# Split weight rows in units, expert down weights in 8 KB runs, and routing weights in two rounded parts

### Which function is being tuned?

```python
def swiglu(x, norm_g, w_gate, w_up, w_down):
    h = rms_norm(x, norm_g)
    return (jax.nn.silu(h @ w_gate) * (h @ w_up)) @ w_down      # 1024 -> 2816 -> 1024

p_lat = h_lat @ w_in                                            # token mixer, 1024 wide inputs
p_ctx = h_ctx @ w_in

def swiglu_2(h, w_gu, w_down):                                  # each expert: 1024 -> 2 x 256, 256 -> 1024
    gate, up = jnp.split(h @ w_gu, 2, axis=-1)
    return (jax.nn.silu(gate) * up) @ w_down                    # times the token's routing weight, summed over its 8 experts
```

### What was edited?

- Units: a list (`headed`) of 19 units keeps two plain float32 rows at their start. The other 28 split units have none: all their rows go in chunks. The buffer of rounded weights becomes a ring of three chunks (it had three fixed places), and ScalarE and VectorE split the first two chunks of the next unit before they take the results of the present one.
- Units' weights come in two transfers, the first four rows and the rest, the first of them released by a chunk of the slot's last user, not by its end. The split of the hidden activations for the down product is done in three parts, two of them during the gate and up units.
- Experts' down weights are laid out so that each partition reads 8 KB in one run (two rows of 4 KB before); to match, the gate's silu and its product read and write the hidden columns even ones first.
- Routing weights are written as a rounded part and a rest; prepare takes 6 columns of rounded operands in place of 3 of float32, and VectorE adds the two parts.

The diff, cut to its core:

```diff
-WHOLE, STEP = 2, 2
+STEP, RING, HEAD, FRONT = 2, 3, 2, 4
...
+        headed = [(name, j) for name in ("w_in", "w_ck", "w_cv", "w_out", "w_cq", "w_co") for j in range(6)]
+        headed += [("ctx", 3), ("gate_up", 0), ("lat", LAT_UNITS[0])]
...
-            u.whole = kd if split is None else WHOLE
-            for c in range(u.whole, kd, STEP):
+            u.head = kd if split is None else HEAD if name in headed else 0
+            for c in range(u.head, kd, STEP):
                 chunks += 1
-                u.chunks[c] = chunks, by_chunk.get(c)
-                by_chunk[c] = u
+                place = chunks % RING
+                u.chunks[c] = Chunk(chunks, place * STEP, by_place.get(place))
...
 def sync_unit(k, sp, name):
-    u = k.units[name]
+    u, S = k.units[name], k.S
+    if u.before is not None:
+        sp.wait_ge(*(u.before.chunks[FRONT - STEP].done if u.before.chunks else u.before.done))
+    for place, view in u.loads:
+        sp.e.dma_start(place(k.slots[u.slot])[:, 0:u.front], view[:, 0:u.front]).then_inc(S[f"front{u.slot}_landed"].sem, 16)
     if u.before is not None:
         sp.wait_ge(*u.before.done)
     for place, view in u.loads:
-        sp.e.dma_start(place(k.slots[u.slot]), view).then_inc(k.S[f"weights{u.slot}_landed"].sem, 16)
+        sp.e.dma_start(place(k.slots[u.slot])[:, u.front:], view[:, u.front:]).then_inc(S[f"back{u.slot}_landed"].sem, 16)
 
 
...
-    down_v = k.a["w_expert_down_2"][0].rearrange("e (k p) c -> e p k c", p=P)
+    down_v = k.a["w_expert_down_2"][0].rearrange("e (p k) c -> e p (k c)", p=P)
...
-        sp.e.dma_start(k.down[s][:, 2 * own:2 * own + 2, :], down_v[bass.ds(e, 1)].rearrange("n p k c -> p (n k) c")).then_inc(
+        sp.e.dma_start(k.down[s][:, 2 * own:2 * own + 2, :].rearrange("p k c -> p (k c)"),
+                       down_v[bass.ds(e, 1)].rearrange("n p c -> p (n c)")).then_inc(
             S[f"expert_down{s}_landed"].sem, 16)
...
+def tensor_unit(k, pe, name, left, middle=None):
+    u = k.units[name]
+    if u.head:
+        tensor_head(k, pe, name, left)
+        if middle is not None:
+            middle()
+    for c in u.chunks:
+        tensor_chunk(k, pe, name, c, left)
+        if c == 0 and middle is not None:
+            middle()
+def tensor_open(k, pe, u, t):
+    b = 2 * u.slot + t
+    if u.start:
+        x = k.open[b] = k.use((u.name, t), b)
+        pe.wait_ge(k.emptied[b], x.n - 1)
+    k.uses[u.name, t] = k.open[b]
+    return k.bank[b]
+def tensor_head(k, pe, name, left):
+    u = k.units[name]
+    for t in range(NT):
+        o = tensor_open(k, pe, u, t)
+        pe.wait_ge(k.S[f"front{u.slot}_landed"], u.landed)
+        pe.wait_ge(*k.turn_done[left])
+        for r in range(u.head):
+            mm = pe.e.matmul(o[:, :], u.left[:, r, t * P:(t + 1) * P], k.slots[u.slot][:, r, :], start=(r == 0), stop=False)
+    if left in k.head_order:
+        mm.then_inc(pe.up(k.S["head_done"]), 1)
+        assert k.S["head_done"].n == k.head_at(left), name
...
+def tensor_chunk(k, pe, name, c, left):
     S, u = k.S, k.units[name]
-    landed = S[f"weights{u.slot}_landed"]
-    for t in range(NT):
-        b = 2 * u.slot + t
-        if u.start:
-            x = k.open[b] = k.use((name, t), b)
-            pe.wait_ge(k.emptied[b], x.n - 1)
-        k.uses[name, t] = k.open[b]
-        pe.wait_ge(landed, u.landed)
-        pe.wait_ge(*whole_ready)
-        for r in range(u.whole):
-            mm = pe.e.matmul(k.bank[b][:, :], u.left[:, u.r0 + r, t * P:(t + 1) * P], k.slots[u.slot][:, r, :],
-                             start=u.start and r == 0, stop=u.stop and r == u.kd - 1)
-        if u.split is None:
-            mm.then_inc(pe.up(k.filled[b]), 1)
-            u.done = pe.last
-
-
-def tensor_unit_chunk(k, pe, name, c, split_ready):
-    S, u = k.S, k.units[name]
-    pe.wait_ge(S["weights_low"], u.chunks[c][0])
-    pe.wait_ge(*split_ready)
+    chunk = u.chunks[c]
+    pe.wait_ge(S["weights_low"], chunk.number)
+    pe.wait_ge(S["left_low"], k.left_at(left))
+    if c == 0 and left in k.head_order:
+        pe.wait_ge(S["head_low"], k.head_at(left))
     final = u.stop and c + STEP >= u.kd
     for t in range(NT):
         b, ts = 2 * u.slot + t, slice(t * P, (t + 1) * P)
+        o = tensor_open(k, pe, u, t) if c == 0 else k.bank[b]
         for r in range(c, c + STEP):
-            wh, wl = u.split.weights_high[:, r - WHOLE, :], k.weights_low[:, u.slot * k.KD + r, :]
-            row = u.r0 + r - u.split.left_skips
-            lh = u.split.left_high[:, row, ts]
-            ll = u.split.left_low[:, u.r0 + r, ts]
-            pe.e.matmul(k.bank[b][:, :], lh, wh, start=False, stop=False)
-            pe.e.matmul(k.bank[b][:, :], lh, wl, start=False, stop=False)
-            mm = pe.e.matmul(k.bank[b][:, :], ll, wh, start=False, stop=final and r == u.kd - 1)
+            wh, wl = u.split.weights_high[:, chunk.at + r - c, :], k.weights_low[:, u.slot * k.KD + r, :]
+            lh, ll = u.split.left_high[:, u.r0 + r, ts], u.split.left_low[:, u.r0 + r, ts]
+            pe.e.matmul(o[:, :], lh, wh, start=u.start and r == 0, stop=False)
+            pe.e.matmul(o[:, :], lh, wl, start=False, stop=False)
+            mm = pe.e.matmul(o[:, :], ll, wh, start=False, stop=final and r == u.kd - 1)
         if final:
             mm.then_inc(pe.up(k.filled[b]), 1)
     if not final:
         mm.then_inc(pe.up(S["chunk_done"]), 1)
-    u.chunks[c] += (pe.last,)
-    u.done = pe.last
+    chunk.done = u.done = pe.last
...
-    for t in range(NT):
-        mm = e.matmul(k.bank[b][:, 0:3], flat(pick, t).bitcast(F32), k.pair_route[:, t, :, bass.ds(n.at, 1)].rearrange("p a n -> p (a n)"),
+
+    for t in range(NT):
+        mm = e.matmul(k.bank[b][:, 0:6], flat(pick, t), k.pair_route[:, t, :, bass.ds(n.at, 1)].rearrange("p a n -> p (a n)"),
...
-    scalar_left(k, act, "ffn", k.act_t, k.ffn_split, 0, k.uses["ffn_turn", 3].emptied)
+    scalar_left(k, act, "ffn", k.act_t, k.ffn_split, k.uses["ffn_turn", 3].emptied)
     for j in range(k.D_FF // 256):
-        scalar_unit(k, act, ("gate_up", j))
+        scalar_unit(k, act, ("gate_up", j), 2)
+        if j in (5, 9):
...
+        scalar_unit(k, act, ("gate_up", j + 1) if j + 1 < k.D_FF // 256 else ("down", 0, 0), 0, 2)
         for t in range(NT):
...
+    scalar_unit(k, act, ("down", 0, 0), 2)
+    scalar_left_hidden(k, act, 2)
+    for r0 in range(0, k.KF, KD):
         for half in range(2):
-            scalar_unit(k, act, ("down", r0, half))
...
+def scalar_left_hidden(k, act, n):
+    r0 = n * k.KD
+    ks = slice(r0, min(r0 + k.KD, k.KF))
+    act.wait_ge(*k.uses["hidden_turn", ks.stop // 2 - 1].emptied)
+    act.e.activation(k.down_split.left_high[:, ks, :], k.hidden_t[:, ks, :], ACT.Copy).then_inc(act.up(k.S["left_high"]), 1)
+    assert k.S["left_high"].n == k.left_at(f"down{n}")
...
+def scalar_unit(k, act, name, lo=0, hi=None):
+
     u, S = k.units[name], k.S
-    act.wait_ge(S[f"weights{u.slot}_landed"], u.landed)
-    before = u.chunks[c][1]
-    if before is not None:
-        act.wait_ge(*before.chunks[c][2])
-    act.e.activation(u.split.weights_high[:, c - WHOLE:c - WHOLE + STEP, :], k.slots[u.slot][:, c:c + STEP, :],
-                     ACT.Copy).then_inc(act.up(S["weights_high"]), 1)
+    for c in list(u.chunks)[lo:hi]:
+        chunk = u.chunks[c]
+        act.wait_ge(S[f"{'front' if c < FRONT else 'back'}{u.slot}_landed"], u.landed)
+        if chunk.before is not None:
...
+def scalar_silu(k, e, h, b):
+    return e.activation(k.exp_hidden[h].rearrange("p (two n) -> p two n", two=2),
+                        k.bank[b][:, 0:k.D_EXP].rearrange("p (n two) -> p two n", two=2), ACT.Silu)
...
+def vector_unit(k, dve, name, lo=0, hi=None):
     u, S = k.units[name], k.S
-    dve.wait_ge(S["weights_high"], u.chunks[c][0])
-    high = u.split.weights_high[:, c - WHOLE:c - WHOLE + STEP, :].bitcast(F32)
-    low = k.weights_low[:, u.slot * k.KD + c:u.slot * k.KD + c + STEP, :]
-    dve.e.tensor_tensor(low, k.slots[u.slot][:, c:c + STEP, :], high, ALU.subtract).then_inc(dve.up(S["weights_low"]), 1)
+    for c in list(u.chunks)[lo:hi]:
+        chunk = u.chunks[c]
+        dve.wait_ge(S["weights_high"], chunk.number)
+        high = u.split.weights_high[:, chunk.at:chunk.at + STEP, :].bitcast(F32)
...
-    dve.e.tensor_copy(k.pair_route[:, :, 0:2, :], k.bank[u.b][:, NT * N_EXP:2 * NT * N_EXP].rearrange(
-        "p (t a n) -> p t a n", t=NT, a=2)).then_inc(dve.step(), 1)
+    route = k.bank[u.b][:, NT * N_EXP:2 * NT * N_EXP].rearrange("p (t a n) -> p t a n", t=NT, a=2)
+    dve.e.tensor_copy(k.pair_route[:, :, 0:2, :], route).then_inc(dve.step(), 1)
     dve.wait_ge(S["number_landed"], 16)
     for t in range(NT):
-        dve.e.tensor_scalar(k.pair_route[:, t, 2, :], k.number[:, :].to_broadcast([P, N_EXP // 2]), float(P * t), None,
-                            ALU.add).then_inc(dve.step(), 1)
+        for a in (2, 5):
```

(150 more changed lines are left out.)

118 lines of the change are left out of this document (71 added, 47 removed).

### What did one profiled run look like?

One profiled execution on the slowest core, in us unless ns is written; L12 is line 12 of the kernel. 1 busy time (PEld: TensorE's weight loads), 2 busy tenths in 40 slices (PEclk: granted clock), 3 DMA queues, 4 the chain that ended last, 5 costly groups with the idle time before them and its releaser, 6 DMA issues.

```text
span 1441.6 us, 18951 instructions
## 1 busy us (share of the span) xinstructions
PE 1335.1 (93%) x7465; PEld 804.1 (56%) x7466; DVE 504.6 (35%) x888; ACT 414.1 (29%) x701; POOL 30.5 (2%) x60
## 2 busy tenths in 40 slices
PE   6999888899999999899998895899999999999996
PEld 3676666766666676577766544554445444445442
DVE  3325734363322434632456305222222222222222
ACT  4225532353422334433462012111111111111111
POOL 1000000010000001000000001000000000000000
PEclk9999899999999999999999897899999999999998
DMA  8863323346876544355520184089999999999991
GB/s 317 273 218 117 117 88 117 117 167 211 294 266 214 208 166 163 145 202 179 178 117 1 59 321 177 1 321 394 408 413 413 412 408 402 411 409 413 413 406 51
DMA packets 112395, 349.82 MB, mean 243 GB/s; under 512 B 5293, under 2 KB 32419, under 8 KB 104016
## 3 DMA queue, kind: packets, MB, share of 16 engines
q1 hardware_dynamic: 109928, 343.91, 62.1%
q10 hardware_dynamic: 2408, 5.11, 1.0%
HBM read 347.93 MB, written 1.07 MB: 242 GB/s over the span
## 4 chain that ended last, share of the span: by engine, by line
PE 87%; DVE 7%; ACT 3%; DMA 1%; issue 1%; SPq 1%; POOL 0%; POOLq 0%; DVEq 0%; ACTq 0%
PE bank L1268 16%; PE bank L773 12%; PE bank L792 9%; PE bank L794 8%; PE bank L793 8%; PE bank L1283 8%; PE bank L1291 3%; PE bank L1252 2%; PE bank L1115 2%; PE bank L1292 2%; PE bank L1253 2%; PE bank L823 2%; DMA work<-in_mem 1%; PE bank L1260 1%; PE bank L1147 1%; DVE weights_low L1972 1%
## 5 line engine op out<-in xcount | busy, mean ns | idle before, releaser
L773 PE MATMUL bank<-weights,act_t 128*128 128x512 f32 x336 | 155.4, 610 | 18.3 <-DVE act_t L1934 9.4
L773 PEld LDWEIGHTS bank<-weights,act_t 128*128 128x128 f32 x336 | 64.5, 195 | 88.4 <-issue 86.7
L1268 PE MATMUL bank<-weights,mem_t 128*32 128x512 f32 (+1 forms) x992 | 113.2, 594 | 0.0
L1268 PE MATMUL bank<-work,mem_t 128*32 128x512 f32 (+1 forms) x992 | 113.2, 594 | 0.0
L2487 DVE TENSOR_TENSOR result_low<-bank,result 128x512 fp32r<-128x512 f32 x64 | 44.3, 692 | 126.0 <-ACT result L1810 126.0
L1972 DVE TENSOR_TENSOR weights_low<-weights,ffn_split_weights_high 128x1024 fp32r<-128x1024 f32 x58 | 68.1, 1221 | 39.3 <-ACT ffn_split_weights_high L1517 39.2
L1787 ACT ACTIVATE work<-bank 128x256 f32<-128x256 f32 x32 | 12.3, 384 | 233.4 <-PE bank L1268 233.4
L2481 DVE SCALAR_TENSOR_TENSOR work<-work,small,bank 128x256 f32<-128x256 f32 x32 | 15.4, 481 | 176.4 <-ACT work L1787 176.4
L1517 ACT ACTIVATE ffn_split_weights_high<-weights 128x1024 fp32r<-128x1024 f32 x58 | 58.0, 1050 | 51.6 <-DMA weights<-in_w_down 30.0
L1810 ACT ACTIVATE result<-bank 128x512 fp32r<-128x512 f32 x64 | 38.2, 597 | 109.6 <-PE bank L1283 109.6
L1268 PEld LDWEIGHTS bank<-work,mem_t 128*32 128x32 f32 (+1 forms) x992 | 31.9, 111 | 67.1 <-issue 66.8
(11 more groups left out here) (395 smaller groups left out, 2316.9 us busy)
## 6 DMA issues: line engine op xcount, KB each, us to landing
work<-in_w_expert_gu SPq DMA_DIRECT2D x32, 2048.0 KB, 12.0
weights<-in_w_expert_gu SPq DMA_DIRECT2D x32, 2048.0 KB, 11.4
weights<-in_w_in SPq DMA_DIRECT2D x20, 2048.0 KB, 7.8
work<-in_w_expert_down SPq DMA_DIRECT2D x32, 1024.0 KB, 10.8
side_slot<-in_w_expert_down SPq DMA_DIRECT2D x32, 1024.0 KB, 8.8
side_slot<-in_w_ada SPq DMA_DIRECT2D x12, 2048.0 KB, 8.0
weights<-in_w_gate SPq DMA_DIRECT2D x11, 1024.0 KB, 5.3
weights<-in_w_up SPq DMA_DIRECT2D x11, 1024.0 KB, 7.9
```

The costliest lines, as they stand in the source:

```text
L773: mm = pe.e.matmul(k.bank[b][:, :], u.left[:, u.r0 + r, t * P:(t + 1) * P], k.slots[u.slot][:, r, :], start=u.start and r == 0, stop=u.sto ...
L1268: mm = e.matmul(k.bank[b][lo:hi, :], k.gathered[s][:, x, lo:hi], k.gu[s][:, own * k.KD + x, :], start=(x == 0), stop=(x == k.KD - 1))
```

### How long did it take before?

| What | Value |
|---|---|
| Median of 3 runs (lowest to highest) | 1443.91 us (1443.31 to 1444.21) |
| The profiled execution: its time, its span | 1443.3 us, 1441.6 us |
| TensorE (PE) busy | 1335.1 us, 93% |
| Weight loads of TensorE (PEld) busy | 804.1 us, 56% |
| VectorE (DVE), ScalarE (ACT) busy | 504.6 us, 414.1 us |
| HBM read | 347.93 MB |
| Mean granted TensorE clock | 0.966 of full speed |

### Faster or slower?

The kernel now needs 1.5% less time.

The kernel after takes 1421.75 us (median of 4 runs, 1421.12 to 1423.9), the kernel before 1444.06 us beside it (1443.31 to 1444.42): a ratio of 0.9849, 95% interval 0.9832 to 0.9866. It is 22.3 us faster, inside the range of the prediction, 8.8 us above its likeliest time. The profiled execution took 1422.33 us over a span of 1420.6 us, 21.0 us less than the span before.

The account below looks back on a forecast made before the run. TensorE was taken to bound both changed stages: 1443.9 us less 20 (heads) and 10 (prepare) gives 1414 us, fewer gaps and small new waits about cancelling. Predicted 1413 us, 8 times in 10 between 1400 and 1427 us.

Parts of the forecast that it names:

- TensorE sets the pace in both stages, and 0.71 us per unit are saved: Gate and up units and experts: TensorE bounds both; a 3.43 us head becomes a 2.72 us chunk, 20 us over 28 units.
- The price, one more split per unit, stays behind TensorE's 2.72 us per chunk: Units: an added split, 1.05 us on ScalarE and 1.22 us on VectorE, stays below TensorE's 2.72 us; few new waits.
- Fewer gaps where stages meet, and small new waits, about cancel: Whole kernel: these two effects offset each other, leaving the sum at about 1414 us.
- Prepare saves 0.30 us or more per pair: Experts: prepare falls from 0.54 us in four pieces to at most 0.24 us in two, 10 us over 32 pairs.
- The transfers keep up: Experts: transfers, busy throughout at 408 GB/s, feed a faster TensorE faster, or it lives on what was loaded ahead.
- the other case: Experts: transfers hold the old pace, 10 us are lost and the time is 1424 us; no separate chance given.
- The risk named: 28 units without a head each wait about 2.3 us for the split: 64 us against 30 gained, 1478 us.

### Why was the prediction right, and where its sum was off?

The main cause of the gain is the plain float32 rows that 28 of the 47 split units no longer have. The head of a unit (two plain rows for two halves of the tokens) took 3.43 us on the chain of waits; the same rows as 12 matmuls of rounded operands take 2.72 us. Two gate and up units went from 30.96 to 29.57 us, and with all plain rows put back, and the rest of the change kept, the kernel took 1435.0 us in place of 1421.75 us: 13.3 of the 22.3 us. Most of the rest is the shorter prepare (the products that give a pair's routing weights and token numbers), 6.8 us over the 31 pairs from the second on.

Per product of 128 rows, 3.43 us for 4 products are 0.86 us as float32, against 3 x 0.227 = 0.68 us as three rounded ones. The Trainium skill says (FP8 and Floating Point Precision, "TensorE Precision Notes") that true float32 takes four passes through the array, the high and low parts of both operands in all combinations. The trace comes near that: 0.86 us are 3.8 rounded matmuls of 0.227 us.

The forecast was 30 us, 20 from the units and 10 from prepare; the profiled spans differ by 21.0 us. Of the missing 9 us, 6.7 were lost in the two context units behind the feed-forward layer, 3 in prepare and 1.3 where the experts begin; the down units gave 2 us more than forecast.

- **TensorE sets the pace in both stages, and 0.71 us per unit are saved: right.** Nine gate and up units gave 7.0 us (6.4 forecast), ten latent units 7.7 us (7.1). The six down units gave 6.3 us (4.3): before, the first of their heads ran at a granted clock of 0.68, in 5.37 us in place of 3.43 us. The rounded matmuls in its place ran at 1.00; with all plain rows put back the clock was 0.68 there again.
- **The price, one more split per unit, stays behind TensorE's 2.72 us per chunk: right in all stages but one.** A split still takes 1.06 us on ScalarE and 1.22 us on VectorE, and in the gate and up units the chain passes from matmul to matmul.
- **"Fewer gaps where stages meet, and small new waits, about cancel": this step failed.** The mean price of a split was compared with TensorE's time per chunk, but behind the feed-forward layer the two engines also have two norms and the forget gates to do. There a plain head had covered the split. Without it TensorE waits 3.23 us and then runs at half its clock for some 5 us. The stretch from the first context unit to the first latent unit went from 32.3 to 37.6 us instead of becoming 1.4 us shorter, 6.7 us in all. With the plain rows kept in just these two units, the stretch took 32.6 us and the kernel 1418.2 us. Putting the awaited split ahead of a norm did not help (1423.0 us): TensorE then waited 2.53 us for a later split of the same unit.
- **Prepare saves 0.30 us or more per pair: right in its mechanism, too large in size.** The forecast divided prepare's 0.54 us among its four pieces and gave two pieces 0.12 us each. The pieces do start 0.12 to 0.13 us apart, but from the last one to the next product 0.18 us pass, however many there are, and the forecast put that at nothing. So two pieces take 0.32 us, not 0.24 us: 0.22 us are saved per pair, 7 us over 32 pairs and not 10. Made to the kernel before alone, this change took it from 1444.8 to 1437.3 us.
- **The transfers keep up: right.** The forecast counted on it and priced the other case, that the transfers, busy at a share of 1.00 with 408 GB/s, hold the experts at their old pace. That did not come: with a faster TensorE the rate rose to 416 GB/s at the same share. It was not the longer runs that made room: with the down weights back in runs of 4 KB the kernel took 1423.3 us, not to be told from 1421.75 us, at 415 GB/s. The longer runs, and the even-first columns with them, are worth no measurable time.
- **Not foreseen:** where the experts begin, the stretch up to the second pair's gate and up product is 1.3 us longer, though prepare is shorter in it. The shared expert's down product takes 9.31 us in place of 7.91 us; with the new prepare alone it takes 9.34 us, so this comes with the new prepare. The next gather and the first pair's down product take 10.67 us at a granted clock of 0.68, as before (10.61 us), but with the new prepare alone they took 7.38 us at 1.00. Why the clock fell in one and not in the other is open.

The risk named, that each of the 28 units would wait about 2.3 us for its first split, came true in one unit, at 3.23 us.

What the other parts of the change (transfers in halves, the ring, the early splits) are worth in the kernel after is open. By themselves they show no gain beyond the noise: with all plain rows back, but with these parts and the new prepare, the kernel took 1435.0 us (ratio 0.9934, 0.9918 to 0.9951); with the new prepare alone 1437.3 us (0.9952, 0.9935 to 0.9968). The intervals overlap. But units without plain rows lean on the early splits, and units without both were not tried.

### What carries over to other kernels?

Work that is moved from the engine that sets the pace onto helpers is paid for where the helpers are busiest, not at their average load: list, for each stage, what stands ahead of the new work in the helper's program order, and keep the old form in the units where that is long. A slow form that needs no preparation (here two plain float32 rows) is also a cover for the preparation of what follows it. And a transfer share of 1.00 says that something was under way all the time, not that no more could be moved (here it was 1.00 at 409 GB/s and again at 415 GB/s); the waits of the engine that consumes the data say which it is.

### What did the runs show of the hardware?

- After the wait of 3.23 us TensorE's granted clock was 0.50 (1.2 GHz of 2.4 GHz) for about 5 us, and some 12 matmuls took 0.43 us in place of 0.227 us each: the clock cost 2.4 us on top of the wait. The Trainium skill (TensorE: Matmul & The Clock Gate, "What's actually happening") says that the throttled clock is the default and that activity releases it; the trace agrees, with 0.50 behind the idle stretch and 0.98 in the window after it.
- A pause of the same length was not always followed by a lower clock: behind the same two waits of 1.00 and 0.82 us, where the experts begin, the same gather and down product ran at 0.68 in the kernel before (10.61 us) and at 1.00 with the routing change alone (7.38 us).
- The DMA share stayed at 1.00 while the rate went from 409 to 415 GB/s over the same 300 us window of the experts, in runs of 4 KB as in runs of 8 KB. The Trainium skill (DMA: Bandwidth & Descriptors, "Where 436 GB/s comes from") gives about 358 GB/s, one core's half of what an HBM stack gives two, as what binds a transfer from HBM; with this program on one core 415 GB/s came from HBM, and the measurement decides.
- Prepare's matmuls, of 3 float32 or 6 rounded columns, started 0.12 to 0.13 us apart, as those of a gather with 256 columns did (0.12 us). From the start of the last one to the first product behind it 0.18 us passed, behind four as behind two.
